# Output projection blocks placed one or two at a time among the last heads of attention

## The chip, the cores and the metric

The kernel runs on one core of a Trainium2 chip, as one program. Its time is the device time of one execution in microseconds (us). Before the change it is 1485.34 us, the median of three runs (1483.59 to 1485.56).

## The reference

The model is a two-layer trunk over 272 tokens (16 learned ones and 256 of the input), 1024 features wide. Layer 0 is a recurrent mixer and a dense feed-forward. Layer 1 is attention with 16 heads, and a mixture of eight experts of which each token uses two. The change lies at the end of the attention, cut here to what it computes:

```python
s = (einsum('bqhd,bkhd->bhqk', qn, k_nope) + einsum('bqhr,bkr->bhqk', qp, k_pe)) * ATTN_SCALE
mask = cid[None, :] <= cq[:, None]
p = softmax(where(mask, s, MASK_VALUE), axis=-1)
o = einsum('bhqk,bkhd->bqhd', p, v)          # per head, 64 wide; 16 heads make 1024
h = h + o @ w_o                               # w_o: 1024 x 1024, the output projection
hf = rmsnorm(h, norm_ffn[layer])
h = h + moe_swiglu(hf, w_router, w1, w3, w2)
```

All arithmetic is in float32. A token sees the keys of its own and of earlier chunks of 64.

## The kernel before

Each engine has its own written-out list of instructions; semaphores tie them together. Nothing schedules them: the order in the source is the order on the engine. Tokens lie along the free axis and features along the 128 partitions.

**Products.** A weight is split by ScalarE (its high part, rounded, line 382) and VectorE (the rest, line 390) into `w_hi` and `w_lo`, the operand likewise into `a_hi` and `a_lo`. A product is then three matmuls, `three`, lines 412 to 414. Weights come in units of 1 MB; `w_hi` and `w_lo` hold two units each, in two slots. A unit's slot is free for the unit after next when its last product is done (semaphore `w_used`).

**A head.** For each of the 16 heads TensorE makes keys and queries, the scores (`score_products`, L1867 to L1869), four turns (transposes against the identity) of the probabilities (L1968, or L1897 after the change) and five products with the values (L1953 to L1957; after, L1885 to L1889). Between scores and turns VectorE finds the maximum (L1608) and ScalarE the exponential (L1269). Between turns and value products ScalarE copies the turned probabilities from PSUM bank 6 to `probT` (L1260). The loop `for s in range(HEADS + 4)` is a pipeline: in step s TensorE makes queries of head s, value products of head s - 4, scores of head s - 1, and turns of head s - 3. Heads go in groups of four. When a group's value products are done, VectorE divides by the sums (L1555, L1560) into `o_rows`; TensorE turns these with `turn_outputs` (L1727); ScalarE (L1251) and VectorE (L1568) split them into `a_hi` and `a_lo`, where group g is blocks 2g and 2g + 1 of the projection's input. `o_lo_ready` counts the groups that are done.

**The projection.** `w_o` is four units, `U_AO + q`, q from 0 to 3, each 256 output features. `ao_blocks(q, ks)` makes the blocks ks of unit q: a block is two banks of 128 features by three matmuls, six in all. Eight blocks, one for each 128 rows of `w_o`, sum up in one pair of banks: 4 and 5 for even units, 0 and 1 for odd ones. The scores of heads use banks 0 and 1 too. After a unit, VectorE adds the banks to `h` (L1637). `rows_of` turns parts of the new `h` into rows (L1982) for the experts and makes the router's logits (L1987). The units 2 and 3 are split when units 0 and 1 are done.

**Order at the end, before.** When the queries of all heads are done, step 16 makes the last scores, then blocks 0 to 3 of unit 0, then the value products of head 12 and the turns of head 13. Steps 17 and 18 are value products and turns alone, in step 17 with the outputs of group 2 turned between. Step 19 makes blocks 4 and 5 of unit 0 and the value products of head 15. After the loop the last group's outputs are turned, and blocks 6 and 7 and the eight blocks of unit 1 follow, then `rows_of(0)`. Behind all that the experts run, two thirds of the whole time, as one long row of products with weights loaded from memory (`m_raw`).

Of the kernel before, what the change touches and what calls it, by code (L numbers as in the profile page):

```python
# [30 lines left out]
P = 128  # L31
D = 1024
KD = D // P
# [16 lines left out]
HEADS = 16  # L50
# [91 lines left out]
def trunk(nc, norm_final, norm_ffn, rnn_w_in, rnn_w_a, rnn_w_i, rnn_w_out, kv_w_down, kv_w_up, q_w_down, q_w_up,  # L142
          attn_w_out, ffn_w1, ffn_w3, ffn_w2, moe_router, moe_w1, moe_w3, moe_w2, consts, tokens, vectors, out):
    ctx = ExitStack()
    with ctx:
# [95 lines left out]
        v_sb = probs_r.sb("v_sb", [P, 2, NT, 4, VH + 1])  # L241
        prob = probs_r.sb("prob", [P, 3, PROB_COLS])
        probT = probs_r.sb("probT", [P, 2, 4 * P])
# [53 lines left out]
        B = [b[:, :] for b in banks]  # L297
# [7 lines left out]
        def S(name):  # L305

            if name not in names:
                names[name] = ctx.enter_context(nc.semaphore(name))
            return names[name]
# [5 lines left out]
        ident = const[:, C_IDENT:C_IDENT + P]  # L315
# [284 lines left out]
        def outputs(t):  # L600

            return (B[2], B[7])[t][:, 0:4 * (VH + 1)].rearrange("p (h n) -> p h n", h=4)
# [1129 lines left out]
        def _(pe):  # L1732
# [121 lines left out]
            def score_products(j):  # L1854
# [6 lines left out]
                if j >= 2:  # L1861
# [7 lines left out]
                pe.matmul(second[:, T - P:T], q1, k_head[0:n, b, 0:P], start=True,  # L1869
                          stop=True).then_inc(S("scored"), 1)  # L1870

            def ao_banks(q):
                return B[4:6] if q % 2 == 0 else B[0:2]

# [14 lines left out]
                if ks[-1] == KD - 1:  # L1889
                    last.then_inc(S("w_used"), 1)  # L1890

            for s in range(HEADS + 4):
                if s < HEADS:
                    g, hh = s // 4, s % 4
                    slot = (U_H + g) % 2
# [28 lines left out]
                    for k in range(KQ):  # L1924
                        c0 = hh * P
# [3 lines left out]
                    if hh == 3:  # L1929

                        pe.wait_ge(S("q_psum"), s + 1)
                        pe.sem_inc(S("w_used"), 1)
                if s == HEADS:

                    score_products(HEADS - 1)
                    ao_blocks(0, range(4), lambda k: pe.wait_ge(S("o_lo_ready"), k // 2 + 1))
                if s == HEADS + 3:
                    ao_blocks(0, range(4, 6), lambda k: pe.wait_ge(S("o_lo_ready"), k // 2 + 1))
                if s >= 4:

                    j, b = s - 4, s % 2
                    pe.wait_ge(S("probT_ready"), j + 1)
                    g, hh = j // 4, j % 4
                    if hh == 0:
                        pe.wait_ge(S("pads_set"), 1)
                        pe.wait_ge(S("v_ready"), g + 1)
                        pe.wait_ge(S("v_few_ready"), 2 * g + 2)
                        if g:
                            pe.wait_ge(S("o_evacuated"), g)
                    v = v_sb[:, g % 2, :, hh, :]  # L1950
                    o0, o1 = outputs(0)[:, hh, :], outputs(1)[:, hh, :]
                    pT = probT[:, b, :].rearrange("p (n q) -> p n q", n=4)
                    pe.matmul(o0, pT[:, 0, :], v[:, 0, :], start=True, stop=False)  # L1953
                    pe.matmul(o0, pT[0:16, 3, :], v[0:16, 1, :], start=False, stop=True)
                    pe.matmul(o1, pT[:, 1, :], v[:, 0, :], start=True, stop=False)
                    pe.matmul(o1, pT[:, 2, :], v[:, 2, :], start=False, stop=False)
                    pe.matmul(o1, pT[32:48, 3, :], v[32:48, 1, :], start=False, stop=True).then_inc(S("weighted"), 1)  # L1957
                if 1 <= s < HEADS:
                    score_products(s - 1)
                if s >= 9 and s % 4 == 1:  # L1960
                    turn_outputs(pe, (s - 9) // 4)
                if 3 <= s < HEADS + 3:
                    j, r = s - 3, s % 3
                    pe.wait_ge(S("exp_done"), j + 1)
                    if j == 0:
                        pe.wait_ge(S("pads_set"), 1)
                    for n, c0 in enumerate((0, 304, 176, 128)):
                        last = pe.transpose(B[6][:, n * P:(n + 1) * P], prob[:, r, c0:c0 + P], ident)  # L1968
                    last.then_inc(S("p_transposed"), 1)
            turn_outputs(pe, 3)  # L1970
            def rows_of(q):

                pe.wait_ge(S("ao_added"), 2 * q + 2)
                if q >= 2:
                    pe.wait_ge(S("rows_squared"), q - 1)
                if q == 0:
                    pe.wait_ge(S("router_gain"), 1)
                ks = (2 * q, 2 * q + 1)
                cols = [slice(t0 + N_META, t0 + N_META + P) for t0, _ in OUT_TILES]
                for t in range(NO):  # L1980
                    for j, k in enumerate(ks):
                        last = pe.transpose(B[2 + q % 2][:, (NO * t + j) * P:(NO * t + j + 1) * P], h[:, k, cols[t]],  # L1982
                                            ident)
                last.then_inc(S("h_rows"), 1)
                for t in range(NO):
                    for k in ks:
                        last = pe.matmul(B[6 + t][:, 0:N_EXPERTS], h[:, k, cols[t]], router[:, k, :], start=k == 0,  # L1987
                                         stop=k == KD - 1)
                if q == 3:
                    last.then_inc(S("logits_psum"), 1)  # L1990

            pe.wait_ge(S("o_lo_ready"), 4)
            ao_blocks(0, range(6, KD))
            ao_blocks(1, range(KD))
            rows_of(0)
            ao_blocks(2, range(KD))
            rows_of(1)
# [62 lines left out]
```

## Time and profile before

| | |
|---|---|
| Median of the runs | 1485.34 us |
| Profiled execution | 1483.73 us |
| Its span, first instruction to last | 1481.9 us |
| TensorE busy | 1430.1 us, 97% |
| VectorE busy | 1173.9 us, 79% |
| ScalarE busy | 1013.2 us, 68% |
| Mean granted clock of TensorE | 0.978 |

All times in the rows are microseconds from the first instruction. The profile gives for each engine when an instruction starts and how long it takes; matmuls overlap, so the time from one start to the next says what one costs. A matmul of float32 shows as two records (x2). The granted clock is what TensorE got of its full speed. In the rows, "idle before" stands in brackets, with what ended it.

### The profile page before, as it was taken

To read this page: it belongs to the slowest core of one execution; us is meant where nothing else is said; L and a number is where in the kernel's file an instruction comes from. 1 tells how busy PE (TensorE), PEld (TensorE's weight loads), DVE (VectorE), ACT (ScalarE), POOL (GpSimd) and SP (SyncE) were. 2 spreads that over 40 slices of the span, in tenths; PEclk is the share of its full clock that TensorE was granted. 3 is DMA by queue.
4 is the path that set the end of the run, shared out by engine and by line. 5 is a ranking of instruction groups with operands and counts; after the bars stand their busy time and mean duration, and the time that the engine had idled before them with its cause. 6 is when DMAs were issued, how large, how long until landed. Compare 5 with 4: busy or idle time off the path is not lost.

```text
span 1481.9 us, 21510 instructions
## 1 busy us (share of the span) xinstructions
PE 1430.1 (97%) x7602; PEld 1226.6 (83%) x7602; DVE 1173.9 (79%) x1395; ACT 1013.2 (68%) x1260; POOL 26.9 (2%) x29
## 2 busy tenths in 40 slices
PE   9999999978988999999999999999999999999995
PEld 8889999977978788788788888878888888888884
DVE  7866665485635789888888888888888889888895
ACT  6866664345535677777777777777777777777773
POOL 0000000000000000000000000000000000001000
PEclk9999999998978999999999999999999999999998
DMA  9435556453221899999999999999999999999990
GB/s 277 143 111 173 170 171 225 161 174 117 73 86 56 306 368 373 369 375 375 351 382 377 347 370 380 378 357 369 376 352 377 381 347 384 377 363 365 394 369 31
DMA packets 211960, 427.17 MB, mean 288 GB/s; under 512 B 8000, under 2 KB 63808, under 8 KB 211904
## 3 DMA queue, kind: packets, MB, share of 16 engines
q1 hardware_dynamic: 208848, 415.88, 77.9%
q0 software_dynamic: 2912, 10.49, 1.8%
q8 instruction: 34, 0.56, 0.2%
q14 instruction: 22, 0.18, 0.0%
q10 hardware_dynamic: 144, 0.06, 0.0%
HBM read 420.63 MB, written 5.77 MB: 288 GB/s over the span
## 4 chain that ended last, share of the span: by engine, by line
PE 89%; DVE 4%; ACT 4%; issue 2%; DMA 1%; DVEq 0%; ACTq 0%; POOL 0%; POOLq 0%
PE bank L780 21%; PE bank L782 21%; PE bank L781 21%; PE bank L412 6%; PE bank L413 6%; PE bank L414 6%; PE bank L718 2%; PE bank L474 1%; PE bank L514 1%; ACT m_hi L653 1%; DVE m_lo L659 1%; PE bank L1968 1%; DMA raw<-in_rnn_w_in 1%; ACT w_hi L457 1%; DVE normed L536 0%
## 5 line engine op out<-in xcount | busy, mean ns | idle before, releaser
L659 DVE TENSOR_TENSOR m_lo<-m_raw,m_hi 128x1024 fp32r<-128x1024 f32 x672 | 790.2, 1220 | 108.0 <-ACT m_hi L653 107.6
L653 ACT ACTIVATE m_hi<-m_raw 128x1024 fp32r<-128x1024 f32 x672 | 674.2, 1053 | 230.1 <-PE bank L782 230.1
L780 PE MATMUL bank<-m_hi,xe_hi 128*128 128x512 f32 x896 | 358.3, 400 | 2.1 <-issue 2.1
L782 PE MATMUL bank<-m_hi,xe_lo 128*128 128x512 f32 x896 | 354.1, 395 | 0.0
L781 PE MATMUL bank<-m_lo,xe_hi 128*128 128x512 f32 x896 | 353.9, 395 | 0.0
L780 PEld LDWEIGHTS bank<-m_hi,xe_hi 128*128 128x128 f32 x896 | 169.3, 189 | 39.8 <-issue 2.2
L782 PEld LDWEIGHTS bank<-m_hi,xe_lo 128*128 128x128 f32 x896 | 169.0, 189 | 39.7
L781 PEld LDWEIGHTS bank<-m_lo,xe_hi 128*128 128x128 f32 x896 | 169.3, 189 | 37.8
L780 PE MATMUL bank<-m_hi,gt_hi 128*128 128x512 f32 x448 | 178.1, 397 | 1.0 <-DVE gt_lo L848 1.0
L782 PE MATMUL bank<-m_hi,gt_lo 128*128 128x512 f32 x448 | 177.1, 395 | 0.0
L781 PE MATMUL bank<-m_lo,gt_hi 128*128 128x512 f32 x448 | 176.8, 395 | 0.0
L412 PE MATMUL bank<-a_hi,w_hi 128*128 128x272 f32 (+1 forms) x552 | 162.1, 294 | 7.2 <-DVE a_lo L540 4.0
L413 PE MATMUL bank<-a_lo,w_hi 128*128 128x272 f32 (+1 forms) x552 | 161.5, 293 | 0.0
L414 PE MATMUL bank<-a_hi,w_lo 128*128 128x272 f32 (+1 forms) x552 | 160.9, 291 | 0.0
L382 ACT ACTIVATE w_hi<-raw 128x1024 fp32r<-128x1024 f32 (+6 forms) x101 | 92.0, 953 | 84.3 <-PE bank L414 84.0
L390 DVE TENSOR_TENSOR w_lo<-raw,w_hi 128x1024 fp32r<-128x1024 f32 (+6 forms) x101 | 107.5, 1100 | 43.1 <-ACT w_hi L382 41.5
L412 PEld LDWEIGHTS bank<-a_hi,w_hi 128*128 128x128 f32 x552 | 106.9, 194 | 9.0 <-issue 6.3
L413 PEld LDWEIGHTS bank<-a_lo,w_hi 128*128 128x128 f32 x552 | 106.4, 193 | 0.2
L414 PEld LDWEIGHTS bank<-a_hi,w_lo 128*128 128x128 f32 x552 | 106.3, 193 | 0.0
L780 PEld LDWEIGHTS bank<-m_hi,gt_hi 128*128 128x128 f32 x448 | 84.4, 188 | 20.5 <-DVE gt_lo L848 1.4
L782 PEld LDWEIGHTS bank<-m_hi,gt_lo 128*128 128x128 f32 x448 | 84.3, 188 | 19.8
L781 PEld LDWEIGHTS bank<-m_lo,gt_hi 128*128 128x128 f32 x448 | 84.4, 188 | 19.0
(269 smaller groups left out, 1403.3 us busy)
## 6 DMA issues: line engine op xcount, KB each, us to landing
m_raw<-in_moe_w SPq DMA_DIRECT2D x336, 1024.0 KB, 6.2
raw<-in_ffn_w SPq DMA_DIRECT2D x22, 1024.0 KB, 5.1
raw<-in_ffn_w SPq DMA_DIRECT2D x8, 1408.0 KB, 6.1
raw<-in_rnn_w_in SPq DMA_DIRECT2D x7, 1024.0 KB, 9.3
raw<-in_attn_w_out SPq DMA_DIRECT2D x4, 1024.0 KB, 5.1
y_rows<-y_rows POOLq DMA_DIRECT2D x7, 512.0 KB, 6.3
raw<-in_rnn_w_out SPq DMA_DIRECT2D x3, 1024.0 KB, 5.2
raw<-in_q_w_up SPq DMA_DIRECT2D x4, 576.0 KB, 5.4
```

Source lines behind the costliest of these rows:

```text
L382: last = act.activation(hi, r, ACT.Copy)
L390: last = dve.tensor_tensor(lo, r, hi.bitcast(F32), ALU.subtract)
L412: pe.matmul(o, wh, xh, start=first, stop=False)
L413: pe.matmul(o, wh, xl, start=False, stop=False)
L414: return pe.matmul(o, wl, xh, start=False, stop=last)
L457: act.activation(w_hi[:, r_slot(u), R_HALVES[n]], r_raw(u)[:, R_HALVES[n]], ACT.Copy).then_inc(S("r_hi_ready"), 1)
L653: act.activation(m_hi[:, u % SPLIT, cols], m_raw[:, u % RAW, cols], ACT.Copy).then_inc(S("m_hi_ready"), 1)
L659: dve.tensor_tensor(m_lo[:, u % SPLIT, cols], m_raw[:, u % RAW, cols], m_hi[:, u % SPLIT, cols].bitcast(F32), ALU.subtract).then_inc(S("m_ ...
L718: last = pe.transpose(GT[:, j * P:(j + 1) * P], gated[:, j * P:(j + 1) * P], ident)
L780: pe.matmul(o, xh, wh, start=first, stop=False)
L781: pe.matmul(o, xh, wl, start=False, stop=False)
L782: return pe.matmul(o, xl, wh, start=False, stop=last)
```

## The change

The loop now runs to step 15 only, and the four steps behind it are written out. The value products and the turns of probabilities become two functions, `values(j)` and `turn_probs(j)`, with the same instructions and waits. Between them stand blocks of the projection: 0 and 1, then 2, then 3, then 4, then 5 of unit 0, then 0 to 3 of unit 1, and behind the turned outputs of group 3 blocks 6 and 7 of unit 0 and 4 to 7 of unit 1. Unit 1 writes banks 0 and 1, so its first block waits for the last exponential. `turn_outputs(2)` moves behind the turns of head 14.

```diff
--- before.py
+++ after.py
@@ -1869,6 +1869,34 @@
                 pe.matmul(second[:, T - P:T], q1, k_head[0:n, b, 0:P], start=True,
                           stop=True).then_inc(S("scored"), 1)
 
+            def values(j):
+                b = j % 2
+                pe.wait_ge(S("probT_ready"), j + 1)
+                g, hh = j // 4, j % 4
+                if hh == 0:
+                    pe.wait_ge(S("pads_set"), 1)
+                    pe.wait_ge(S("v_ready"), g + 1)
+                    pe.wait_ge(S("v_few_ready"), 2 * g + 2)
+                    if g:
+                        pe.wait_ge(S("o_evacuated"), g)
+                v = v_sb[:, g % 2, :, hh, :]
+                o0, o1 = outputs(0)[:, hh, :], outputs(1)[:, hh, :]
+                pT = probT[:, b, :].rearrange("p (n q) -> p n q", n=4)
+                pe.matmul(o0, pT[:, 0, :], v[:, 0, :], start=True, stop=False)
+                pe.matmul(o0, pT[0:16, 3, :], v[0:16, 1, :], start=False, stop=True)
+                pe.matmul(o1, pT[:, 1, :], v[:, 0, :], start=True, stop=False)
+                pe.matmul(o1, pT[:, 2, :], v[:, 2, :], start=False, stop=False)
+                pe.matmul(o1, pT[32:48, 3, :], v[32:48, 1, :], start=False, stop=True).then_inc(S("weighted"), 1)
+
+            def turn_probs(j):
+                r = j % 3
+                pe.wait_ge(S("exp_done"), j + 1)
+                if j == 0:
+                    pe.wait_ge(S("pads_set"), 1)
+                for n, c0 in enumerate((0, 304, 176, 128)):
+                    last = pe.transpose(B[6][:, n * P:(n + 1) * P], prob[:, r, c0:c0 + P], ident)
+                last.then_inc(S("p_transposed"), 1)
+
             def ao_banks(q):
                 return B[4:6] if q % 2 == 0 else B[0:2]
 
@@ -1889,7 +1917,7 @@
                 if ks[-1] == KD - 1:
                     last.then_inc(S("w_used"), 1)
 
-            for s in range(HEADS + 4):
+            for s in range(HEADS):
                 if s < HEADS:
                     g, hh = s // 4, s % 4
                     slot = (U_H + g) % 2
@@ -1930,44 +1958,36 @@
 
                         pe.wait_ge(S("q_psum"), s + 1)
                         pe.sem_inc(S("w_used"), 1)
-                if s == HEADS:
-
-                    score_products(HEADS - 1)
-                    ao_blocks(0, range(4), lambda k: pe.wait_ge(S("o_lo_ready"), k // 2 + 1))
-                if s == HEADS + 3:
-                    ao_blocks(0, range(4, 6), lambda k: pe.wait_ge(S("o_lo_ready"), k // 2 + 1))
                 if s >= 4:
-
-                    j, b = s - 4, s % 2
-                    pe.wait_ge(S("probT_ready"), j + 1)
-                    g, hh = j // 4, j % 4
-                    if hh == 0:
-                        pe.wait_ge(S("pads_set"), 1)
-                        pe.wait_ge(S("v_ready"), g + 1)
-                        pe.wait_ge(S("v_few_ready"), 2 * g + 2)
-                        if g:
-                            pe.wait_ge(S("o_evacuated"), g)
-                    v = v_sb[:, g % 2, :, hh, :]
-                    o0, o1 = outputs(0)[:, hh, :], outputs(1)[:, hh, :]
-                    pT = probT[:, b, :].rearrange("p (n q) -> p n q", n=4)
-                    pe.matmul(o0, pT[:, 0, :], v[:, 0, :], start=True, stop=False)
-                    pe.matmul(o0, pT[0:16, 3, :], v[0:16, 1, :], start=False, stop=True)
-                    pe.matmul(o1, pT[:, 1, :], v[:, 0, :], start=True, stop=False)
-                    pe.matmul(o1, pT[:, 2, :], v[:, 2, :], start=False, stop=False)
-                    pe.matmul(o1, pT[32:48, 3, :], v[32:48, 1, :], start=False, stop=True).then_inc(S("weighted"), 1)
+                    values(s - 4)
                 if 1 <= s < HEADS:
                     score_products(s - 1)
                 if s >= 9 and s % 4 == 1:
                     turn_outputs(pe, (s - 9) // 4)
-                if 3 <= s < HEADS + 3:
-                    j, r = s - 3, s % 3
-                    pe.wait_ge(S("exp_done"), j + 1)
-                    if j == 0:
-                        pe.wait_ge(S("pads_set"), 1)
-                    for n, c0 in enumerate((0, 304, 176, 128)):
-                        last = pe.transpose(B[6][:, n * P:(n + 1) * P], prob[:, r, c0:c0 + P], ident)
-                    last.then_inc(S("p_transposed"), 1)
+                if s >= 3:
+                    turn_probs(s - 3)
+
+            def outputs_ready(k):
+                pe.wait_ge(S("o_lo_ready"), k // 2 + 1)
+
+            score_products(HEADS - 1)
+            ao_blocks(0, range(0, 2), outputs_ready)
+            values(HEADS - 4)
+            turn_probs(HEADS - 3)
+            ao_blocks(0, range(2, 3), outputs_ready)
+            values(HEADS - 3)
+            turn_probs(HEADS - 2)
+            turn_outputs(pe, 2)
+            ao_blocks(0, range(3, 4), outputs_ready)
+            values(HEADS - 2)
+            turn_probs(HEADS - 1)
+            ao_blocks(0, range(4, 5), outputs_ready)
+            values(HEADS - 1)
+            ao_blocks(0, range(5, 6), outputs_ready)
+            pe.wait_ge(S("exp_done"), HEADS)
+            ao_blocks(1, range(0, 2), outputs_ready)
             turn_outputs(pe, 3)
+            ao_blocks(1, range(2, 4), outputs_ready)
             def rows_of(q):
 
                 pe.wait_ge(S("ao_added"), 2 * q + 2)
@@ -1989,9 +2009,8 @@
                 if q == 3:
                     last.then_inc(S("logits_psum"), 1)
 
-            pe.wait_ge(S("o_lo_ready"), 4)
-            ao_blocks(0, range(6, KD))
-            ao_blocks(1, range(KD))
+            ao_blocks(0, range(6, KD), outputs_ready)
+            ao_blocks(1, range(4, KD), outputs_ready)
             rows_of(0)
             ao_blocks(2, range(KD))
             rows_of(1)
```

TensorE, head 12's last value product to head 14's first, before. Banks 2 and 7 take value products, bank 6 turned probabilities, bank 3 turned outputs.

```order
L1957 MATMUL bank7<-v_sb_100,probT_102 128x65
L1968 MATMUL bank6<-const_49,prob_101 128x128 x4
L1953 MATMUL bank2<-v_sb_100,probT_102 128x65
L1954 MATMUL bank2<-v_sb_100,probT_102 128x65
L1955 MATMUL bank7<-v_sb_100,probT_102 128x65
L1956 MATMUL bank7<-v_sb_100,probT_102 128x65
L1957 MATMUL bank7<-v_sb_100,probT_102 128x65
L1727 MATMUL bank3<-const_49,o_rows0_57 128x128 x4
L1968 MATMUL bank6<-const_49,prob_101 128x128 x4
L1953 MATMUL bank2<-v_sb_100,probT_102 128x65
```

The turns of probabilities are followed straight by value products that need their copy. The same engine after the change, from block 2 of unit 0 (banks 4 and 5), past the value products of head 13, to block 3:

```order
L414 MATMUL bank5<-a_hi_86,w_lo_61 128x256
L1885 MATMUL bank2<-v_sb_100,probT_102 128x65
L1886 MATMUL bank2<-v_sb_100,probT_102 128x65
L1887 MATMUL bank7<-v_sb_100,probT_102 128x65
L1888 MATMUL bank7<-v_sb_100,probT_102 128x65
L1889 MATMUL bank7<-v_sb_100,probT_102 128x65
L1897 MATMUL bank6<-const_49,prob_101 128x128 x4
L1727 MATMUL bank3<-const_49,o_rows0_57 128x128 x4
L412 MATMUL bank4<-a_hi_86,w_hi_56 128x256
L413 MATMUL bank4<-a_lo_87,w_hi_56 128x256
```

A block now stands ahead of each value set, and the turned outputs (bank 3) stand behind the turned probabilities (bank 6), no longer ahead of them.

TensorE around the turns of the last outputs, before: blocks 4 and 5, the end of head 15's value products, then the turns and blocks 6 and 7.

```order
L414 MATMUL bank5<-a_hi_86,w_lo_61 128x256
L1953 MATMUL bank2<-v_sb_100,probT_102 128x65
...
L1957 MATMUL bank7<-v_sb_100,probT_102 128x65
L1727 MATMUL bank3<-const_49,o_rows1_58 128x128 x4
L412 MATMUL bank4<-a_hi_86,w_hi_56 128x256
...
L414 MATMUL bank5<-a_hi_86,w_lo_61 128x256
L412 MATMUL bank0<-a_hi_86,w_hi_56 128x256
```

The turns stand straight behind the value products whose result they turn, and blocks 6 and 7 behind the turns. The same place after, from the last value product of head 15:

```order
L1889 MATMUL bank7<-v_sb_100,probT_102 128x65
L412 MATMUL bank4<-a_hi_86,w_hi_56 128x256
...
L412 MATMUL bank0<-a_hi_86,w_hi_56 128x256
...
L414 MATMUL bank1<-a_hi_86,w_lo_61 128x256
L1727 MATMUL bank3<-const_49,o_rows1_58 128x128 x4
L412 MATMUL bank0<-a_hi_86,w_hi_56 128x256
...
L414 MATMUL bank1<-a_hi_86,w_lo_61 128x256
L412 MATMUL bank4<-a_hi_86,w_hi_56 128x256
```

Block 5 and two blocks of unit 1 (banks 0 and 1) stand ahead of the turns, and two more behind them, ahead of blocks 6 and 7 (bank 4). The lists of ScalarE, VectorE and the load queue are the same as before.

## Rows read from the trace of the kernel before

**Rows 1.** The page, part 2: TensorE's granted clock in 40 slices of 37 us.
```profile
PEclk9999999998978999999999999999999999999998
```

**Rows 2.** Sums by stretch: busy us of each engine, granted clock, DMA share, GB/s.
```profile
406.00:409.40 3.40, 3.40 (x27) 3.13 (x26) 1.83 (x5) 2.33 (x5) 0.00 (x0) 1.00 0.02 5
...
338.10:341.50 3.40, 1.40 (x12) 1.18 (x10) 2.55 (x6) 1.03 (x3) 0.00 (x0) 1.00 0.00 0
...
422.00:426.80 4.80, 4.11 (x28) 3.33 (x27) 0.31 (x1) 2.19 (x4) 0.00 (x0) 1.00 0.73 245
...
426.90:447.20 20.30, 17.07 (x73) 15.25 (x72) 6.50 (x13) 6.71 (x9) 0.00 (x0) 0.50 0.15 52
...
600.00:800.00 200.00, 199.43 (x890) 161.98 (x889) 176.45 (x169) 151.86 (x166) 5.14 (x4) 1.00 1.01 370
```

**Rows 3.** Instructions in time, TensorE, 405 to 455 us: start, us, engine, line.
```profile
406.25 0.33 PE L1953 MATMUL bank<-v_sb,probT 128*128 128x65 f32 x2
...
408.64 0.60 PE L1727 MATMUL bank<-const,o_rows 128*128 128x128 f32 x4
...
409.08 0.60 PE L1968 MATMUL bank<-const,prob 128*128 128x128 f32 x4
...
409.43 0.37 PE L412 MATMUL bank<-c_hi,w_hi 128*128 128x272 f32 x1
...
419.08 0.37 PE L412 MATMUL bank<-a_hi,w_hi 128*128 128x256 f32 x1
...
422.01 0.33 PE L1953 MATMUL bank<-v_sb,probT 128*128 128x65 f32 x2
...
423.58 0.66 PE L1968 MATMUL bank<-const,prob 128*128 128x128 f32 x4
...
424.92 0.44 PE L1953 MATMUL bank<-v_sb,probT 128*128 128x65 f32 x2 [0.69 <-ACT probT L1260]
...
427.33 1.06 PE L1968 MATMUL bank<-const,prob 128*128 128x128 f32 x4
...
429.07 0.69 PE L1953 MATMUL bank<-v_sb,probT 128*128 128x65 f32 x2 [0.69 <-ACT probT L1260]
...
432.74 0.56 PE L412 MATMUL bank<-a_hi,w_hi 128*128 128x256 f32 x1
...
435.44 0.52 PE L1953 MATMUL bank<-v_sb,probT 128*128 128x65 f32 x2
...
439.38 1.12 PE L1727 MATMUL bank<-const,o_rows 128*128 128x128 f32 x4 [1.13 <-DVE o_rows L1560]
...
441.90 0.58 PE L412 MATMUL bank<-a_hi,w_hi 128*128 128x256 f32 x1 [1.41 <-DVE a_lo L1568]
...
451.50 0.60 PE L1982 MATMUL bank<-const,h 128*128 128x128 f32 x4
...
452.75 0.37 PE L412 MATMUL bank<-a_hi,w_hi 128*128 128x256 f32 x1
```

**Rows 4.** Instructions in time, ScalarE and VectorE, 424 to 448 us.
```profile
424.27 0.60 ACT L1260 ACTIVATE probT<-bank 128x512 f32<-128x512 f32 x1 [4.37 <-PE bank L1968]
...
425.40 1.06 ACT L382 ACTIVATE w_hi<-raw 128x1024 fp32r<-128x1024 f32 x1
...
438.56 0.76 DVE L1560 TENSOR_TENSOR o_rows<-bank,p_inv 128x256 f32<-128x256 f32 x2
...
440.53 0.60 ACT L1251 ACTIVATE a_hi<-bank 128x512 fp32r<-128x512 f32 x1 [6.81 <-PE bank L1727]
...
441.16 0.69 DVE L1568 TENSOR_TENSOR a_lo<-bank,a_hi 128x512 fp32r<-128x512 f32 x1 [1.84 <-ACT a_hi L1251]
...
444.93 2.00 ACT L382 ACTIVATE w_hi<-raw 128x1024 fp32r<-128x1024 f32 x2 [2.29 <-PE bank L414]
...
446.02 2.36 DVE L390 TENSOR_TENSOR w_lo<-raw,w_hi 128x1024 fp32r<-128x1024 f32 x2 [0.39 <-ACT w_hi L382]
```

**Rows 5.** Waits from 400 us to the end, the load queue (SP): us, times, longest.
```profile
SPq L637 <- DVE m_lo L659: 788.3, 329, 12.8
```

## The prediction

> **What bounds the kernel now.** I read the page first, where the row of TensorE's granted clock has dents in its first half: an 8 in the tenth slice, a 7 and an 8 in the twelfth and thirteenth, a slice being 37 us [rows 1]. Then the sums by stretch, which resolve the 7: from 426.9 to 447.2 us TensorE runs at 0.50, its lower level of 1.2 GHz, where the stretch ahead ran at 1.00, that is 2.4 GHz [rows 2]. This is the end of attention, which the change touches. The order of TensorE's instructions in time shows what stands there [rows 3]. From 419.08 it makes 24 projection products without a pause, then come the four last heads one after the other, each a set of value products (L1953 to L1957) and four turns of the next head's probabilities (L1968), with nothing to fill the time in which ScalarE copies the turned probabilities out. 12 more products start at 432.74, the last outputs are turned at 439.38, and only from 441.90 does the engine run without a pause again, until the first turns of h rows at 451.50. The reader is to see four waits in this stretch. ScalarE and VectorE rows show what each wait consists of [rows 4].
>
> **The frame of the sum.** I count from the first projection product (419.08) to the first turn of rows (451.50), 32.42 us in the trace [rows 3]. The same instructions stand between these two points after the change: 96 products (units 0 and 1, eight blocks of six each), four value sets, three turns of probabilities, two turns of outputs. Only their order differs, and no other engine's list changes.
>
> At the upper clock the pieces cost, from start to next start [rows 3]: 24 products 422.01 - 419.08 = 2.93, so a block of six 0.73 and twelve 1.46; a value set 423.58 - 422.01 = 1.57; four turns 409.08 - 408.64 = 0.44. At the lower clock, twelve products take 435.44 - 432.74 = 2.70: working time at the lower level is 46% dearer than need be (1 - 1.46/2.70).
>
> All the work at the upper clock is 4 x 2.93 + 4 x 1.57 + 5 x 0.44 = 20.2 us. Before, 12.2 us more are spent. The four waits [rows 3], from where the piece ahead would let the next start, are 424.92 - 423.58 - 0.44 = 0.90, then 429.07 - 427.33 - 0.88 (turns at the lower clock, twice 0.44) = 0.86, 1.13 before the turn at 439.38, and 441.90 - 439.38 - 0.88 = 1.64: together 4.5. The rest, 7.7, is the lower clock; as a check, 20.3 us at 0.50 less the 3.6 us of waits in it, times 0.46, is 7.7.
>
> **What the change leaves of the waits.** After a turn of probabilities starts, the next value set can start 424.92 - 423.58 = 1.34 later (0.66 until the turns end, 0.60 for ScalarE's copy, the rest hand-over) [rows 3, 4].
> - Head 12's set comes after two blocks instead of four; its probabilities were copied long before. No wait.
> - Head 13's set: turn 0.44 and block 2 (0.73) give 1.17, so a wait of 0.17.
> - Head 14's set: turns of probabilities and of outputs and block 3 give 1.61, over 1.34. ScalarE has an exponential and half a weight split ahead of this copy; the split starts 1.13 after the copy of head 13 and takes 1.06 [rows 4], which ends 0.6 before these turns do. No wait.
> - Block 4 needs the low part of group 2's outputs: ScalarE copy 0.60 and VectorE difference 0.69, behind head 14's probability copy. A value set and a turn (2.01) stand in between. No wait. The other half of unit 1's split comes behind these and is used 5 us later.
> - Head 15's set: as head 13's, 0.17.
> - Outputs turned last: VectorE's part ends about 1.1 after the value set (438.56 to 439.32, behind a reciprocal). Block 5 and two blocks of unit 1 are 2.2 long. No wait; it was 1.13.
> - Block 6 of unit 0 needs the last low parts: turns 0.60, copy 0.60, difference 0.69 and three hand-overs are 2.0, against 0.44 + 1.46 of turn and two blocks: 0.1 is left of 1.64.
>
> So 0.44 us of waits remain instead of 4.5.
>
> **What is queued behind.** Unit 0's last block now comes after four blocks of unit 1, so its slot is freed later as seen from unit 1's end. ScalarE begins unit 2's split when that block is done (444.93), and VectorE ends it at 446.02 + 2.36 = 448.38, 3.5 later [rows 4]. TensorE then has four blocks (2.93) and the rows (452.75 - 451.50 = 1.25) before it wants unit 2: 0.6 us to spare where it had 4.4. If that cover were too thin it would cost tenths of a us; bounds 0 and 1.0, I take 0. Scores of heads 14 and 15 lie in the banks that unit 1 fills; their exponentials were done before.
>
> **The clock.** With the remaining waits but the upper clock throughout, the stretch is 20.2 + 0.4 = 20.6 us: 11.8 gained. Whether the clock stays up is the open term, and rows of before lie on either side. From 406.25 to 409.43 a value set, a score set (L1867 to L1869) and eight turns stand between two runs of products, with no idle time, and the clock is 1.00 then and after. From 422 to 426.8, two value sets and the first turns, with an idle gap and no product, it is 1.00 still but falls right behind. From 338.1 to 341.5 TensorE was busy for 1.40 of 3.40 us, and the clock fell behind that too (the 8 of the page) [rows 2, 3]. After the change the thinnest place, from block 2 to block 3, holds one value set and eight turns with 0.17 us idle: 2.6 us against the 3.2 of the first row, though without the score set in it; all other gaps between blocks are 2.0 or less. It is nearest to the stretch at 406, and I take the upper clock. The bounds: all 7.7 us back, or a half-speed period of the same 20.3 us, now filled with work, which loses 20.3 x 0.46 = 9.3, 1.6 more than before, and leaves 4.1 - 1.6 = 2.5 gained.
>
> The Trainium skill (TensorE: Matmul & The Clock Gate, Part 4: PE-mode transpose) says that transposes do not count as busy for the clock as products do. By that rule the place from block 2 to block 3, with eight turns in it, is thinner than it looks; the clock would fall there, and the time would be the first rival's, 1479.6. The row from 406 to 409.4, with eight turns in it at 1.00, speaks against it without refuting it, since scores stand beside them.
>
> **The end of the kernel.** Everything behind 451.50 waits for this chain. In the expert stage ScalarE's and the load queue's waits are behind TensorE: the load queue waits 788.3 us in all for slots that VectorE frees [rows 5], and TensorE is busy 199.43 of 200 us [rows 2]. By the code a load waits for the low part that frees its slot, and the experts' first split waits for the last unit of the projection, so the loads move along. The gain reaches the end whole.
>
> The profiled execution took 1483.73 (span 1481.9, 1.8 around it), 1.6 under the median of 1485.34. From the profiled one the forecast is 1471.9, from the median 1473.5. The runs differ by about the price of a few us at the lower clock, perhaps here; I say 1473.0.
>
> **Rivals.**
> - *The clock still falls* where it did (426.8) and returns after as long a run without pause as from 441.90 to 447.2, 5.3 us. From 426.8 the lower clock stretches value set 14 to 2.9, turn 0.8, block 4 1.35, value set 15 2.9: 434.7. From there products follow each other, so it is back at 440. 13.2 us x 0.46 = 6.1 lost: 5.7 gained, 1479.6; with the full 20.3 us, 2.5 gained, 1482.8. For it: value sets still fill over a third of the stretch. Chance 0.20.
> - *The gain is not passed on*, because the expert stage runs at the rate of its transfers (DMA share 1.01 from 600 to 800 [rows 2]): 1485.3. Against it: the slot waits above. Chance 0.03.
> - *Slower*: the first run of products is cut from 2.93 to 1.46, so the clock falls some 5 us sooner, near 421, and the pauses among the spread blocks keep it from rising. It decides when the lower clock lasts over 11.8/0.46 = 26 us, from 421 to 447; up to the rows' turns and unit 2 (455) it is 34 us, 15.6 lost, 1489. Against it: from 406 to 409.4 as much thin work stood between shorter runs. Chance 0.03.
> - *Unit 2 or unit 1 split late*: 0.5 to 1.0 us off the gain, 1474. Part of the first case.
>
> **How the numbers follow.** Upper clock throughout 0.74, with 1471 to 1475.5 as its own range. Nothing under 0.2% (3 us) can be told from no change. Faster: 0.74 and most of the 0.20, 0.91; same: its rest and the third case, 0.06; slower 0.03. The range from 1471.0 to 1480.5 takes in the falling clock with its early return.
>
> **What would show it.** In the profile after: granted clock 1.00 from 419 to 440; two short waits of TensorE on the copy of probabilities (about 0.2 each) and none on the last o_rows; first row turn near 439.7; expert stage unchanged in length. Wrong would be a 0.50 anywhere in it (first rival), a wait at unit 2 behind the rows, or a last matmul at the old time.

## The result and the profile after

The changed kernel takes 1469.15 us, the median of four runs (1468.44 to 1469.93), against 1485.26 before (four runs). The ratio is 0.9898, 95% interval 0.9886 to 0.9910: 16.1 us faster. The forecast was 1473.0 with a range from 1471.0 to 1480.5, so the time lies under the range. The profiled execution took 1469.21 us, its span 1467.4, against 1483.73 and 1481.9.

The page of the kernel after, parts 1 and 2, TensorE's rows:

```profile
PE 1418.5 (97%) x7602; PEld 1215.9 (83%) x7602; DVE 1174.2 (80%) x1395; ACT 1013.3 (69%) x1260; POOL 26.4 (2%) x29
...
PEclk9999999989998999999999999999999999999998
```

The 7 of [rows 1] is gone, and VectorE and ScalarE do what they did. TensorE's busy time fell by 11.6 us although it makes the same products: they take less time at the upper clock, and 7.6 us of the fall lie in the stretch that the change touches. The sums by stretch of the kernel after (columns as in [rows 2]):

```profile
418.30:439.10 20.80, 20.80 (x158) 19.14 (x158) 8.72 (x20) 9.69 (x16) 0.00 (x0) 1.00 0.44 152
422.50:425.20 2.70, 2.70 (x20) 2.25 (x20) 0.93 (x1) 1.87 (x5) 0.00 (x0) 1.00 0.80 254
456.80:463.20 6.40, 2.30 (x10) 2.21 (x10) 3.91 (x23) 5.99 (x8) 1.29 (x2) 0.50 0.40 164
463.30:466.90 3.60, 3.60 (x17) 3.60 (x18) 3.37 (x7) 3.37 (x4) 1.45 (x2) 0.50 0.02 6
467.00:470.80 3.80, 1.83 (x17) 1.64 (x15) 3.04 (x5) 1.08 (x2) 0.00 (x0) 1.00 0.86 271
471.00:500.00 29.00, 29.00 (x127) 23.50 (x128) 24.80 (x25) 21.13 (x23) 0.00 (x0) 1.00 0.92 323
600.00:800.00 200.00, 199.43 (x890) 162.13 (x889) 177.72 (x170) 151.85 (x166) 4.56 (x3) 1.00 1.01 374
```

The first row is the whole stretch of the change: busy 20.80 of 20.80 us, at the upper clock (2.4 GHz). The second is its thinnest place. Then comes the router, at 0.50 (1.2 GHz). TensorE's instructions in time, the kernel after, at the places that [rows 3] shows of before:

```profile
418.27 0.37 PE L412 MATMUL bank<-a_hi,w_hi 128*128 128x256 f32 x1
...
421.35 0.66 PE L1897 MATMUL bank<-const,prob 128*128 128x128 f32 x4
...
422.70 0.43 PE L1885 MATMUL bank<-v_sb,probT 128*128 128x65 f32 x2
...
426.00 0.33 PE L1885 MATMUL bank<-v_sb,probT 128*128 128x65 f32 x2
...
432.82 0.60 PE L1727 MATMUL bank<-const,o_rows 128*128 128x128 f32 x4
...
434.83 0.39 PE L412 MATMUL bank<-a_hi,w_hi 128*128 128x256 f32 x1
...
439.16 0.60 PE L2002 MATMUL bank<-const,h 128*128 128x128 f32 x4
...
440.41 0.36 PE L412 MATMUL bank<-a_hi,w_hi 128*128 128x256 f32 x1
```

No row carries a bracket: no wait is long enough to be listed. From the first projection product to the first turn of rows it is 439.16 - 418.27 = 20.89 us, where it was 32.42.

So 11.5 of the 14.5 us between the two profiled executions lie in this stretch. The rest lies where no instruction was moved. Ahead of the stretch 0.8 us (418.27 for 419.08). And behind it, where the first expert's rows are gathered (L681) and its first products made (L780). Before, with the sums by stretch and TensorE's instructions:

```profile
475.60:481.40 5.80, 5.78 (x27) 5.80 (x28) 5.22 (x9) 3.41 (x4) 1.45 (x2) 0.50 0.24 67
481.50:484.80 3.30, 1.24 (x9) 1.00 (x8) 1.93 (x3) 1.08 (x2) 0.00 (x0) 1.00 1.05 407
484.90:488.20 3.30, 3.30 (x10) 2.53 (x9) 1.53 (x2) 0.00 (x0) 0.00 (x0) 0.50 0.44 125
```

```profile
475.62 6.59 PE L681 MATMUL bank<-pick,hf 128*128 128x128 f32 x32 [1.49 <-DVE pick L861]
...
484.26 0.47 PE L780 MATMUL bank<-m_hi,xe_hi 128*128 128x512 f32 x1 [2.06 <-issue]
```

and after:

```profile
463.27 5.56 PE L681 MATMUL bank<-pick,hf 128*128 128x128 f32 x32 [1.49 <-DVE pick L861]
...
470.89 0.47 PE L780 MATMUL bank<-m_hi,xe_hi 128*128 128x512 f32 x1 [2.06 <-issue]
```

The reader is to compare the two gathers: 6.59 and 5.56 us for the same 32 records, behind the same wait of 1.49. Before, the clock came back 5.8 us after the gather began, rose for the idle time behind it and fell again under the first expert's products. After, it came back 3.7 us after the gather began and stayed. That makes 8.64 to 7.62 us from the gather to the first expert product, and 1.1 us less from there to the end (997.6 to 996.5): 2.2 us.

The last 1.6 us of the 16.1 stand between the profiled executions and the medians, 1.5 of them in the kernel before.

### The profile page after: what moved, and what is told of

It reads as the page before. It is cut to its first block, busy times and chain, and to the rows that moved or that the text cites. A ratio compares the mean times of both kernels' runs of the same rounds, so it can differ in the third digit from the quotient of the medians.

```text
span 1467.4 us, 21511 instructions
## 1 busy us (share of the span) xinstructions
PE 1418.5 (97%) x7602; PEld 1215.9 (83%) x7602; DVE 1174.2 (80%) x1395; ACT 1013.3 (69%) x1260; POOL 26.4 (2%) x29
## 4 chain that ended last, share of the span: by engine, by line
PE 84%; ACT 6%; DVE 5%; DMA 3%; issue 2%; DVEq 0%; ACTq 0%; SPq 0%; POOL 0%; POOLq 0%
PE bank L780 21%; PE bank L782 21%; PE bank L781 21%; PE bank L412 4%; PE bank L413 4%; PE bank L414 4%; DMA raw<-in_ffn_w 2%; PE bank L718 2%; PE bank L474 1%; ACT w_hi L382 1%; DVE w_lo L390 1%; PE bank L514 1%; ACT m_hi L653 1%; DVE m_lo L659 1%; DMA raw<-in_rnn_w_in 1%
## 5 line engine op out<-in xcount | busy, mean ns | idle before, releaser
L780 PE MATMUL bank<-m_hi,xe_hi 128*128 128x512 f32 x896 | 357.6, 399 | 2.1 <-issue 2.1
L780 PEld LDWEIGHTS bank<-m_hi,xe_hi 128*128 128x128 f32 x896 | 168.8, 188 | 39.7 <-issue 2.2
L780 PE MATMUL bank<-m_hi,gt_hi 128*128 128x512 f32 x448 | 178.1, 398 | 1.0 <-DVE gt_lo L848 1.0
L780 PEld LDWEIGHTS bank<-m_hi,gt_hi 128*128 128x128 f32 x448 | 84.3, 188 | 20.6 <-DVE gt_lo L848 1.4
```

Of the source, the lines that this page charges most:

```text
L780: pe.matmul(o, xh, wh, start=first, stop=False)
```

## The experiments

All runs were timed beside the kernel before, on three occasions and three chips; its medians there were 1483.04, 1483.19 and 1483.40 us. "Stretch" is from the first projection product to the first turn of rows.

**The heads' part alone.** Unit 0's blocks stand as in the change, unit 1's stay together.

```diff
 ao_blocks(0, range(5, 6), outputs_ready)
-pe.wait_ge(S("exp_done"), HEADS)
-ao_blocks(1, range(0, 2), outputs_ready)
 turn_outputs(pe, 3)
-ao_blocks(1, range(2, 4), outputs_ready)
...
-ao_blocks(1, range(4, KD), outputs_ready)
+ao_blocks(1, range(KD), outputs_ready)
```

> Unit 0's blocks stand among the last heads as after the change, unit 1's blocks stay together behind the last turned outputs. Measured so far: 32.42 us from the first projection product to the first turn of rows before, 20.89 after. Theory (the clock is kept by products between the value sets, and unit 1's blocks only cover two waits): the clock stays at 1.00 up to the last value set; the waits on the last output rows (about 0.4) and on the last low parts (about 1.4 to 1.6) come back, so some 23 us, and 1471 to 1472 us in all. Rival (unit 1's blocks around the turned outputs are needed for the clock): it falls behind the last value set and 5 us more are lost, 27 to 28 us, 1475 or more.

Measured: 1474.94 us, ratio 0.9945 (0.9928 to 0.9963). The stretch is 22.74 us. The two waits in it, and the sums by stretch:

```profile
PE bank L412 <- DVE a_lo L1568: 1.4, 1, 1.4
PE bank L1727 <- DVE o_rows L1560: 0.2, 1, 0.2
```

```profile
418.70:441.30 22.60, 20.96 (x158) 19.06 (x157) 9.63 (x19) 9.64 (x16) 0.00 (x0) 1.00 0.42 139
```

The clock stays up with unit 0's blocks alone, and unit 1's blocks are worth 1.85 us of waits, as the theory has it. But the total is 5.8 us over the changed kernel, not 1.85, and over the 1471 to 1472 expected. Between the profiled executions it is 4.4 us: 1.85 in the stretch, 0.35 ahead of it, and 2.2 behind, where the gather takes 6.45 us and the clock falls once more under the first expert. That is the place where the forecast missed too. The other 1.4 us stand between this profiled execution (1473.59) and its median and are not explained.

**Unit 1's part alone.** The heads stand as before.

```diff
-ao_blocks(0, range(0, 2), outputs_ready)
+ao_blocks(0, range(0, 4), outputs_ready)
 values(HEADS - 4)
 turn_probs(HEADS - 3)
-ao_blocks(0, range(2, 3), outputs_ready)
 values(HEADS - 3)
...
```

> The heads stand as before the change, and only unit 1's blocks move around the last turned outputs. Theory: the clock falls near where it fell before (426 to 427 us), the two last waits (2.8 us) go, and the clock comes back sooner since products run without a wait from the last value set on: 26 to 29 us for the stretch against 32.42, 1479 to 1482 us in all. Rival (the filled end is what matters): the stretch is near the 20.89 of the whole change, 1470.

Measured: 1480.65 us, ratio 0.9969 (0.9951 to 0.9986), stretch 29.29 us:

```profile
419.90:427.60 7.70, 7.01 (x52) 6.22 (x51) 1.91 (x7) 2.92 (x7) 0.00 (x0) 1.00 0.82 273
427.70:444.60 16.90, 16.21 (x70) 14.86 (x69) 4.50 (x9) 4.57 (x7) 0.00 (x0) 0.50 0.19 62
```

The fall comes 7.8 us behind the first projection product, as before, the lower clock lasts 17 us instead of 20, the two last waits are gone: the theory's numbers. Three of ten runs took 1473.1 to 1474.0 with a mean granted clock of 0.984 or 0.985, the other seven 1479.9 to 1481.9 with 0.979 or 0.980. The two groups lie 7.8 us apart (1473.5 and 1481.4), which is what 17 us at the lower clock cost (17 x 0.46). Only an execution of the slower group has a trace. So it is inferred, not seen, that in the other three the clock of this stretch did not fall.

**The waits filled, none removed.** Order of before, with products of ones in the four waits.

```diff
 turn_probs(HEADS - 3)
+fill(3, B[7][:, 384:512])      # pe.matmul(bank, ones, ones) three times
 values(HEADS - 3)
 turn_outputs(pe, 2)
 turn_probs(HEADS - 2)
+fill(3, B[7][:, 384:512])
...
+fill(4, B[0][:, 0:P])
 turn_outputs(pe, 3)
+fill(6, B[0][:, 0:P])
```

> Order of before the change, with 3, 3, 4 and 6 idle products of ones (128 columns, float32, results unused) put into the four waits. It removes no wait. Theory (the clock is most of the gain and is lost for want of products): the clock stays at 1.00, the stretch is 32.4 less the 7.7 us of the lower clock, 24 to 26 us, and the whole 1473 to 1477 us. Rival (the waits and what stands behind them are the gain, the clock follows something else): the clock falls as before, and the stretch is 32 to 34 us, 1484 to 1487.

Measured: 1474.46 us, ratio 0.9939 (0.9918 to 0.9960), stretch 24.83 us, clock 1.00 throughout:

```profile
418.90:443.70 24.80, 24.65 (x190) 22.80 (x190) 9.68 (x20) 9.69 (x16) 0.00 (x0) 1.00 0.38 128
422.00:426.80 4.80, 4.78 (x34) 4.07 (x33) 0.52 (x1) 2.19 (x4) 0.00 (x0) 1.00 0.71 235
```

Beside the row 422 to 426.8 of [rows 2] the difference is 4.78 us busy for 4.11. The lower clock is thereby measured by itself: 32.42 - 24.83 = 7.6 us. What is left to 20.89, 3.9 us, is the removed waits.

**One filled place less.** Block 3 stands with block 2.

```diff
-ao_blocks(0, range(2, 3), outputs_ready)
+ao_blocks(0, range(2, 4), outputs_ready)
 values(HEADS - 3)
 turn_probs(HEADS - 2)
 turn_outputs(pe, 2)
-ao_blocks(0, range(3, 4), outputs_ready)
 values(HEADS - 2)
```

> As after the change, but block 3 of unit 0 stands together with block 2 ahead of head 13's value set, so that nothing but turns and value sets stands from there to block 4, 4.9 us with a wait of about 0.45 in it. If the clock stays up, the stretch is 21.2 us and the time 1469.4. Theory (that gap is as thin as the one in front of the fall before the change): the clock falls behind it and comes back within 7 to 14 us, 3 to 6 us lost, 24 to 27 us for the stretch, 1472 to 1475. Rival (what counts is only idle time): no fall.

Measured: 1469.23 us, ratio 0.9904 (0.9886 to 0.9922), stretch 21.20 us. The theory fell: the clock did not.

```profile
424.70:429.70 5.00, 4.75 (x33) 3.96 (x32) 2.55 (x3) 3.04 (x5) 0.00 (x0) 1.00 0.30 92
```

TensorE's only wait in the stretch:

```profile
PE bank L1885 <- ACT probT L1260: 0.3, 1, 0.3
```

Two value sets and twelve turns with no product but 0.3 us idle keep the clock. Before the change it was two value sets, eight turns and 0.69 us idle. All four runs kept it (mean granted clock 0.986 to 0.988). The rival, that idle time is what counts, had it right here, and the changed kernel has more to spare against a fall than the forecast gave it.

**The waits filled with turns.** As the filled waits, but `pe.transpose(bank, ones, ident)` 6, 6, 8 and 12 times.

> Order of before the change; its four waits are filled as in the run with products of ones, but with turns of the ones tile (6, 6, 8, 12 transposes of 128 columns, 0.11 us each, as long as the products were). With products the clock stayed at 1.00 and the stretch took 24.84 us. Theory (turns keep the clock up as products do; the blocks of four turns in it are part of why the changed kernel kept it): clock 1.00, 24.5 to 25.5 us, 1473 to 1476 us. Rival (the Trainium skill, TensorE: Matmul & The Clock Gate, Part 4: PE-mode transpose: transposes do not count as busy): the clock falls near 427 as before, 32 to 34 us, 1483 to 1486 us.

Measured: 1473.08 us, ratio 0.9936 (0.9919 to 0.9952), stretch 24.83 us, the same as with products, and a mean granted clock of 0.986 to 0.988 in all four runs, where the kernel before had 0.978 to 0.981:

```profile
418.40:443.20 24.80, 24.53 (x191) 22.48 (x190) 9.70 (x20) 9.72 (x16) 0.00 (x0) 1.00 0.39 128
422.00:426.80 4.80, 4.77 (x35) 4.12 (x35) 0.99 (x1) 2.19 (x4) 0.00 (x0) 1.00 0.60 193
```

The rule that the prediction weighed (the Trainium skill, TensorE: Matmul & The Clock Gate, Part 4: PE-mode transpose, that transposes do not count as busy) does not hold in this case: transposes of float32 kept the clock as products did.

**Only the first wait filled.** Three products of ones ahead of head 13's value set, else as before.

> Order of before the change, and only the first of the four waits (ahead of head 13's value set) is filled, with 3 products of ones. Theory (the clock fell behind the stretch around this wait, and the later waits are no thinner): the clock stays up past 427 and, if the later gaps hold, throughout: 25 us for the stretch, 1474; if it falls later instead, from some 430 or at the last waits, 28 to 31 us, 1478 to 1481, and the forecast's reading that the whole place is thin is right. Rival (the fall does not hang on that wait): as before, 32.4 us, 1483.

Measured: 1480.87 us, ratio 0.9983 (0.9973 to 0.9993), stretch 28.89 us. One of the ten executions took 7960.49 us; no trace of it was kept, its cause is open, and it hardly moves the median.

```profile
420.90:431.90 11.00, 10.30 (x75) 9.05 (x74) 3.83 (x10) 4.97 (x10) 0.00 (x0) 1.00 0.57 190
432.00:435.30 3.30, 3.30 (x18) 3.30 (x17) 0.77 (x1) 0.60 (x1) 0.00 (x0) 0.50 0.40 120
435.50:438.70 3.20, 2.07 (x13) 1.53 (x12) 1.01 (x4) 0.00 (x0) 0.00 (x0) 1.00 0.51 180
438.90:445.50 6.60, 5.38 (x25) 5.38 (x26) 2.84 (x6) 3.93 (x5) 0.00 (x0) 0.50 0.00 0
```

The fall moves from 7.8 to 11.1 us behind the first projection product, behind the second wait, and comes once more behind the wait for the last output rows. So more than the first of these waits can bring the clock down; 0.6 us of filling only deferred it in this trace.

**Everything behind shifted.** After the change, with 8 or 16 products of ones (0.21 us each) in a stretch that is busy anyway.

```diff
 rows_of(0)
+fill(8, B[4][:, 0:P])
 ao_blocks(2, range(KD))
```

> As after the change, with 8 idle products of ones ahead of unit 2, in a stretch that is busy at the upper clock: all that follows comes 1.7 us later, nothing else. Theory (the other 2 us of the gain are where the gather falls against the moments at which the clock can change; they are the same in each run, and a shift of everything by 1.7 us loses them): gather to first expert product 8.5 to 8.7 us, the clock falls once more in the first expert, 1472.5 to 1473.5 us. Rival (the 2 us come of the change otherwise, or by chance in each run): 1469.2 + 1.7 = 1470.9 with the gather at 7.6, or a mixture of both lengths over the runs.

> As the shift by 8, with 16 idle products, 3.4 us. [...] Rival (each shift costs its own length and no more, or the loss grows with it): 1472.6 too but with 8 at 1470.9, or 1474.7 with a gather of 8.6.

Measured: 1473.88 us with 8 (0.9941, 0.9925 to 0.9958), 1473.24 with 16 (0.9936, 0.9919 to 0.9952). The gathers, with 8 and then with 16:

```profile
464.43 6.34 PE L681 MATMUL bank<-pick,hf 128*128 128x128 f32 x32 [1.49 <-DVE pick L861]
...
472.82 0.48 PE L780 MATMUL bank<-m_hi,xe_hi 128*128 128x512 f32 x1 [2.06 <-issue]
```

```profile
466.93 5.55 PE L681 MATMUL bank<-pick,hf 128*128 128x128 f32 x32 [1.49 <-DVE pick L861]
...
474.53 0.47 PE L780 MATMUL bank<-m_hi,xe_hi 128*128 128x512 f32 x1 [2.05 <-issue]
```

The sums by stretch, two of the run with 8 and one of the run with 16:

```profile
469.80:473.00 3.20, 1.14 (x10) 0.98 (x9) 1.65 (x4) 1.08 (x2) 0.00 (x0) 1.00 1.06 416
473.20:476.50 3.30, 3.30 (x9) 2.54 (x8) 1.79 (x2) 0.00 (x0) 0.00 (x0) 0.50 0.58 186
```

```profile
470.70:480.00 9.30, 7.25 (x40) 6.08 (x40) 6.51 (x8) 3.09 (x4) 0.00 (x0) 1.00 0.88 297
```

With 8 the clock comes back 5.3 us after the gather began, the first expert product follows 8.4 us behind the gather's start, the clock falls once more, and the rest to the end is 998.3 us. With 16 the clock comes back 3.7 us after the gather began and stays up, the first expert product follows 7.6 us behind the gather's start, and the rest is 996.2 us, nearly as after the change (7.6 and 996.5). For this run 7.6 us and 1472.6 us in all had been forecast. In the two traces the added products take 1.8 and 3.5 us. From the first projection product to the end, where what lies ahead does not count, the kernel after takes 1049.1 us, with 8 products more 1053.5, with 16 more 1052.3: the first 8 cost 4.3 us, all 16 only 3.2. Between the medians it is 4.7 and 4.1, and the difference of those two is no more than the runs scatter. The theory stands on the traces: these 2.2 us hang on where the gather falls against the clock's return.

**The changed kernel once more.**

> The changed kernel itself once more, on this chip beside the others. Theory (where the gather meets the clock's return follows from the order of the program and is nearly the same in each run): gather to first expert product 7.5 to 7.7 us again, all runs within 1468 to 1470.5. Rival (it is drawn anew in each run): the gather at 8.4 to 8.7 in the profile, or runs up to 1472.

Measured: 1469.05 us, ratio 0.9910 (0.9893 to 0.9926). The gather again takes 5.56 us and 7.62 to the first expert product, the stretch 20.90. Three of four runs lie at 1468.7 to 1469.3; one took 1472.1, outside what was expected. So the gather's place was the same in both traces and, by the times, in most runs; what the slow one did was not seen.

**The router stage filled.** Products of ones in the waits around the router and the gather, in the kernel after and in the one before.

```diff
 rows_of(3)
+fill(14, B[4][:, 0:P])
 pe.wait_ge(S("chosen_ready"), 1)
...
 last.then_inc(S("ranks_psum"), 1)
+fill(5, B[4][:, 0:P])
 gather(pe, 0)
+fill(7, B[4][:, 0:P])
 pe.wait_ge(S("gates_ready"), 1)
```

> As after the change, with idle products of ones (14, 5 and 7, results unused) in the waits of the router stage: behind the last row turns, ahead of the gather of the first expert's rows and behind it. After the change the gather took 7.62 us to the first expert product, part of it at the lower clock (before the change 8.65). Theory (this stage loses time to the lower clock, and how much depends on where the clock returns): the gather runs wholly at 1.00, 5.4 to 5.7 us, nothing at 0.50 from 450 on, 1466.5 to 1467.5 us in all. Rival (its length is set by ScalarE and VectorE): 7.6 us as it is, 1469.

> The kernel before the change, with the same idle products in the router stage (14, 5 and 7). The difference to before is what the lower clock costs there before the change. Theory: gather 5.4 to 5.7 us for 8.65 and no lower clock in the first expert (1.1 us), so 4.2 us under before, and 12 us over the changed kernel with the same products: the change alone, with the lower clock of that stage out of both, is then worth the 11.5 of its own stretch plus up to 0.8 ahead of it. Rival: 14 to 16 us between the two, if the rest of the gain is not the clock of that stage.

Measured: after 1467.79 us (0.9899, 0.9883 to 0.9916), before 1480.05 (0.9976, 0.9966 to 0.9986). The difference of the two, with this stage's lower clock out of the one and nearly out of the other, is 12.3 us, near the 12 expected. But the kernel before gained 3.1 us by the filling, not the 4.2 expected, and its gather took 7.49 us to the first expert product, not 5.4 to 5.7. Its trace shows more:

```profile
424.10:447.90 23.80, 20.57 (x84) 18.27 (x85) 7.32 (x13) 8.06 (x12) 0.00 (x0) 0.50 0.15 47
```

Up to there this kernel is the one before, instruction for instruction, yet the clock fell 6.0 us behind the first projection product (418.07) instead of 7.8, right behind the first wait of 0.69 us, the lower clock lasted 23.8 us instead of 20.3, and the stretch took 33.86 us (to 451.93) instead of 32.42. So the price of the lower clock in the old order is not one number: the change is worth 11.5 us in its stretch against the first trace and 13.0 against this one. In the kernel after with the filling, the clock is 1.00 from 450 to 500, and the gather takes 3.8 us, but the first expert product comes 6.76 us behind its start and not 5.4 to 5.7. ScalarE and VectorE in time say why:

```profile
461.55 5.78 ACT L653 ACTIVATE m_hi<-m_raw 128x1024 fp32r<-128x1024 f32 x6
467.23 1.05 ACT L792 ACTIVATE xe_hi<-bank 128x512 fp32r<-128x512 f32 x2
...
463.73 4.63 DVE L659 TENSOR_TENSOR m_lo<-m_raw,m_hi 128x1024 fp32r<-128x1024 f32 x4 [0.16 <-DVE gate_id L1698]
468.28 1.28 DVE L854 TENSOR_TENSOR xe_lo<-bank,xe_hi 128x512 fp32r<-128x512 f32 x2
```

The gathered rows lie ready at 466.7, and ScalarE copies them at 467.2, behind its six copies of expert weights. VectorE takes their low part at 468.3, behind four of its own, and the first expert product starts at 469.66, when that is done. With TensorE at speed these two are late next, so the rival was right in part; which of them costs more was not tried. This version is the fastest that was run, 1.4 us under the changed kernel, which is within what the runs can tell apart.

**More filled.** The same, and 10 and 18 products in two waits ahead of the latent keys.

> As after the change with the fill of the router stage (14, 5, 7 products of ones), and 10 and 18 more in the two waits around the norm sums ahead of the latent keys (303 to 311 us), behind which TensorE ran at the lower clock up to 316.8 in the changed kernel. Theory: the clock is up when the latent products start, 1.5 to 2.6 us less: 1465 to 1466.5 us, under both kernels and under 1467.8 of the router's fill alone. Rival (VectorE's low parts pace these products): 1467.8, no less.

Measured: 1468.74 us (0.9905, 0.9889 to 0.9922), nothing gained. The clock stays up to 322.5. But ahead of the query products TensorE now waits 2.11 us for VectorE (b_lo, L540), a wait that the trace of the changed kernel doesn't list, and the clock falls then and twice more up to 353. The first projection product starts at 420.25 us, within what the traces of kernels without this filling show (417.7 to 420.8).

## Why the prediction was wrong

- **The frame, 32.42 us and 20.2 of work at the upper clock.** Right for its trace; the same order took 33.86 us in another. The "46% dearer" is worded wrongly: 2.70 for 1.46 us is 85% dearer, and 46% of the time at the lower clock is what is lost. The sums use it in that sense.
- **The waits that remain, 0.44 us, and the stretch, 20.6.** The stretch was 20.9. The value sets of heads 13 and 15 came 1.35 and 1.34 us after their turns, as reckoned, and for the last output rows and low parts TensorE waited hardly at all. What is above the 20.2 of work, waits and the hand-overs of more and shorter runs, is 0.7.
- **The clock stays up.** Right: in all six traces of kernels that hold the change whole, the stretch takes 20.9 us at 1.00. The reason was half right: the stretch from 406 to 409 was the better comparison, but one place less would have done as well (one filled place less), and what brought the clock down was the waits among this thin work: with all four filled, by products or by turns, it stayed up. A wait of 1.4 us among dense products, in the heads' part alone, did not bring it down.
- **The lower clock's price, 7.7 us.** 7.6 by the filled waits for this trace (32.42 - 24.83), and 9.0 for the other one (33.86 - 24.83). The first rival's "over a third of the stretch" for the value sets is 4 x 1.57 of 20.6, under a third.
- **Unit 2 in time.** Right: its split ended at 437.70 + 2.36 = 440.06, its first product started at 440.41, with 0.35 us to spare for the 0.6 reckoned (2.93 + 1.25 - 3.45 makes 0.7).
- **"The gain reaches the end whole."** This is the step that failed. Nothing was lost behind 451.50, which is all that I looked for; 2.2 us were gained there. The page showed an 8 in the thirteenth slice that the stretch up to 447.2 does not fill, and I took only the 7 apart. The router's fall of the clock stands in the trace of before from 471.3 to 481.4 and again from 484.9 to 488.2. Which instructions lie under such a fall depends on when the stage begins, so its length is not a constant that a change ahead of it leaves alone. The two shifts show it. That the change gained these 2.2 us is therefore luck: they hang on the time at which the stage begins and not on the new order as such. Of the eleven traces without filling at the router, the changed kernel, its repeat, the shift by 16 and three others have 7.3 to 7.6 us from gather to first expert product and 996.0 to 996.7 behind it, and the kernel before, the shift by 8 and three others have 8.4 to 8.7 and 997.6 to 998.3.
- **Ahead of the stretch** 0.8 us were gained by chance: in the fourteen traces of this case the first projection product starts between 417.7 and 420.8 us, with no order in it.
- **From the profiled execution to the median.** The forecast stands 1.1 us above the 1471.9 that the profiled execution gave, as if most of the 1.6 us between it and its median would stay. None did: 1469.21 and 1469.15. The medians of before on three later occasions were 1483.0 to 1483.4, under the 1485.3 of the first, while the changed kernel came to 1469.05 again. Against those the gain is 14.0 to 14.4, near the 14.5 of the two profiles. The later occasions were on three chips, and the record does not say on which the first four runs of before were made; why they lay higher stays open.
- **The sum of it.** Against 1473.0 the time is 3.8 us lower: 2.2 behind the stretch, 0.8 ahead of it, 1.1 of the median, less the 0.3 by which the stretch was longer.
- **The range.** Its lower end stood 2 us under the forecast, for a term, the clock, that could only be reckoned to the whole 7.7 of its stretch. Other places with the lower clock could have moved as well, and two of them show in [rows 1], in the tenth and the thirteenth slice.

## What to carry to other kernels

Count every stretch at the lower clock in the trace, not the one that the change touches: a change that moves later work in time can move each of them on or off costly instructions, by 2 us here for a shift of 1.8. Where TensorE waits often for short times among thin work, filling the waits with work that must be done anyway gains twice, the wait and the clock, here 3.9 and 7.6 us. Filling one wait, or one stage, may only carry the fall to the next.

## What the runs showed of the hardware

- Transposes of float32 against the identity, put into the waits, kept TensorE at the upper clock as products of the same length did: 24.83 us for the stretch with either.
- Adding 1.8 us of work to TensorE's list cost 4.3 us from the first projection product to the end, and adding 3.5 us cost 3.2, by the traces; between the medians it was 4.7 and 4.1.
- The same instructions, in the same order, had the clock fall 7.8 us into the stretch and return after 20.3 us in one trace, and fall after 6.0 us and return after 23.8 us in another: 32.42 and 33.86 us.
- The kernel with unit 1's blocks alone moved had runs at 1473 to 1474 us (mean granted clock 0.984 to 0.985) and at 1480 to 1482 (0.979 to 0.980), and none between.
